# Encoder layer: new order of the memory attention loop, the w_f fold and the gate branches

## What was changed

The diff does the following. In the memory loop VectorE scales the outputs of unit i-3 before it copies the projection of unit i out of PSUM. TensorE issues the scores before the projection, and the first two projections at steps 62 and 64 of the neighbourhood attention instead of 64 and 65. The banks are dealt out anew. The exponential of a bias table is taken in four pieces, at the last four steps of the head pair before. The load of `w_mq` stands behind the last table load instead of ahead of it. The fold of `w_f` moves from behind the column transform into the last two iterations of the memory loop, and VectorE copies it out instead of ScalarE. The gates take the branches in the order 0, 2, 1, so that the Fourier branch comes last.

```diff
-                if hp == 2:
-                    e.wait_ge(v_qz, 8)
-                    e.dma_start(out=wmq, in_=wmq_d).then_inc(d_wmq, 16)
+            e.wait_ge(v_qz, 8)
+            e.dma_start(out=wmq, in_=wmq_d).then_inc(d_wmq, 16)
...
             def query_projection(i):
                 h, tb = i // 4, i % 4
-                if i == 0:
-                    e.wait_ge(a_e, SB[64])
+                if i < 2:
+                    e.wait_ge(a_x, 31 + i)
                     e.wait_ge(d_wmq, 16)
-                if i >= 2:
+                else:
                     e.wait_ge(m_cp, i - 1)
                 for k in range(8):
-                    ins = e.matmul(ps[i % 2][:], ...)
+                    ins = e.matmul(ps[5 + i % 2][:], ...)
                 ins.then_inc(p_mq, 1)
+
+            def fold_wf(q):
+                m, half = q // 2, q % 2
+                if q == 0:
+                    e.wait_ge(d_wf, 16)
+                    e.wait_ge(d_cwf, 16)
+                if q < 2:
+                    e.wait_ge(m_cp, 15 + q)
+                else:
+                    e.wait_ge(v_wf, q - 1)
+                for n, (g, i) in enumerate(FOLD[m]):
+                    ins = e.matmul(ps[5 + q % 2][:], lhsT=cwf[:, i, :], rhs=wf[:, g, half * 512:(half + 1) * 512], ...)
+                ins.then_inc(p_wf, 1)
...
-                if s in (64, 65):
-                    query_projection(s - 64)
+                if s in (62, 64):
+                    query_projection((s - 62) // 2)
...
             for i in range(18):
-                if 2 <= i < 16:
-                    query_projection(i)
                 m, h = i - 2, (i - 2) // 4
                 if i >= 2:
                     e.wait_ge(v_mq, m + 1)
                     if m >= 1:
                         e.wait_ge(a_me, 2 * m)
                     for c in range(2):
-                        e.matmul(ps[3 + c][:], lhsT=kmT[...], rhs=mqb[m % 2], ...).then_inc(p_ms, 1)
+                        e.matmul(ps[c][:], lhsT=kmT[...], rhs=mqb[m % 2], ...).then_inc(p_ms, 1)
+                if 2 <= i < 16:
+                    query_projection(i)
+                if i >= 16:
+                    for q in (4 * (i - 16), 4 * (i - 16) + 1):
+                        fold_wf(q)
                 if 1 <= i < 17:
...
+                if i >= 16:
+                    for q in (4 * (i - 16) + 2, 4 * (i - 16) + 3):
+                        fold_wf(q)
...
             for q in range(20):
                 b, (m, c0, _) = q // 5, ZUSE[q % 5]
                 if q == 0:
-                    e.wait_ge(m_cp, 16)
+                    e.wait_ge(v_wf, 8)
+                elif q == 2:
                     e.wait_ge(m_ln, 16)
...
-            e.wait_ge(d_wf, 16)
-            e.wait_ge(d_cwf, 16)
-            for q in range(8):
-                m, half = q // 2, q % 2
-                z_taken(e, 12 + q)
-                for n, (g, i) in enumerate(FOLD[m]):
-                    ins = e.matmul(ps[(12 + q) % 8][:], lhsT=cwf[:, i, :], rhs=wf[:, g, half * 512:(half + 1) * 512], ...)
-                ins.then_inc(p_wf, 1)
...
-            def bias_exp(hp):
-                e.wait_ge(d_nab[hp % 2], 16 * (hp // 2 + 1))
-                e.activation(out=nab[hp % 2], in_=nab[hp % 2], func=AF.Exp).then_inc(a_nab, 1)
-
-            bias_exp(0)
+            def bias_exp(hp, piece):
+                if piece == 0:
+                    e.wait_ge(d_nab[hp % 2], 16 * (hp // 2 + 1))
+                c = slice(*((0, 7), (7, 14), (14, 20), (20, 26))[piece])
+                e.activation(out=nab[hp % 2][:, c, :], in_=nab[hp % 2][:, c, :], func=AF.Exp).then_inc(a_nab, 1)
+
+            for piece in range(4):
+                bias_exp(0, piece)
...
-                if s in (8, 28, 44):
-                    bias_exp({8: 1, 28: 2, 44: 3}[s])
+                if s // 16 < 3 and s % 16 >= 12:
+                    bias_exp(s // 16 + 1, s % 16 - 12)
...
+            def store_wf(q):
+                m, half = q // 2, q % 2
+                e.wait_ge(p_wf, q + 1)
+                e.tensor_copy(out=Wf2[:, m, half * 512:(half + 1) * 512], in_=ps[5 + q % 2][:]).then_inc(v_wf, 1)
+
             for i in range(19):
+                if i >= 3:
+                    m = i - 3
+                    h, tb = m // 4, m % 4
+                    e.wait_ge(p_mo, m + 1)
+                    e.wait_ge(a_mx, m + 1)
+                    e.tensor_tensor(out=omT[...], in0=ps[3][:], in1=mtf[2 + m % 2], op=ALU.mult).then_inc(v_mo, 1)
                 if i < 16:
...
-                    e.tensor_copy(out=mtq[i % 3], in_=ps[i % 2][:]).then_inc(m_cp, 1)
-                if i >= 3:
-                    m = i - 3
-                    h, tb = m // 4, m % 4
-                    e.wait_ge(p_mo, m + 1)
-                    e.wait_ge(a_mx, m + 1)
-                    e.tensor_tensor(out=omT[...], in0=ps[5][:], in1=mtf[2 + m % 2], op=ALU.mult).then_inc(v_mo, 1)
+                    e.tensor_copy(out=mtq[i % 3], in_=ps[5 + i % 2][:]).then_inc(m_cp, 1)
+                if i >= 16:
+                    for q in {16: (0, 1), 17: (4, 5), 18: (6, 7)}[i]:
+                        store_wf(q)
                 if 1 <= i < 17:
...
+                if i == 16:
+                    store_wf(2)
+                    store_wf(3)
```

More of the change, by code:

```diff
@@ L246, in build @@
         a_ml, a_mx, v_mo = sem("a_ml"), sem("a_mx"), sem("v_mo")
-        d_wf, d_cwf, p_wf, a_wf = sem("d_wf"), sem("d_cwf"), sem("p_wf"), sem("a_wf")
+        d_wf, d_cwf, p_wf, v_wf = sem("d_wf"), sem("d_cwf"), sem("p_wf"), sem("v_wf")
         d_wg, d_wout = [sem("d_wg%d" % i) for i in range(2)], sem("d_wout")
@@ L260, in build, with z_bank, gate_banks @@
         ZUSE = [(0, 0, "a"), (1, 0, "v"), (2, 64, "v"), (2, 0, "v"), (3, 64, "a")]
+        def z_bank(q):
+            return ps[(q + 5) % 8]
+        BR = (0, 2, 1)
+        def gate_banks(idx):
+            return ps[(2 * idx + 1) % 8], ps[(2 * idx + 2) % 8]
         def z_taken(e, q):
@@ L380, in ff_bank, with out_bank, sums_bank @@
         def ff_bank(g):
-            return ps[(g + 2) % 8]
+            return ps[(g + 3) % 8]
+        def out_bank(w):
+            return ps[1 + w % 6]
+        def sums_bank(tb):
+            return ps[(7, 0)[tb % 2]]
         def merged_mul(idx):
@@ L494, in query_projection @@
                 h, tb = i // 4, i % 4
-                if i == 0:
-                    e.wait_ge(a_e, SB[64])
+                if i < 2:
+                    e.wait_ge(a_x, 31 + i)
                     e.wait_ge(d_wmq, 16)
-                if i >= 2:
+                else:
                     e.wait_ge(m_cp, i - 1)
                 for k in range(8):
-                    ins = e.matmul(ps[i % 2][:], lhsT=wmq[:, k, h * 128:(h + 1) * 128], rhs=h_rows(k, 8 * tb, 8), start=(k == 0), stop=(k == 7))
+                    ins = e.matmul(ps[5 + i % 2][:], lhsT=wmq[:, k, h * 128:(h + 1) * 128], rhs=h_rows(k, 8 * tb, 8), start=(k == 0), stop=(k == 7))
                 ins.then_inc(p_mq, 1)
+            def fold_wf(q):
[8 more added lines that the diff above has]
+                for n, (g, i) in enumerate(FOLD[m]):
+                    ins = e.matmul(ps[5 + q % 2][:], lhsT=cwf[:, i, :], rhs=wf[:, g, half * 512:(half + 1) * 512], start=(n == 0), stop=(n == len(FOLD[m]) - 1))
+                ins.then_inc(p_wf, 1)
             e.wait_ge(f_ln, NU1)
@@ L523, in tensor_prog @@
                     row_transform(s // 2)
+            e.wait_ge(a_e, SB[64])
             e.wait_ge(a_ot, 64)
@@ L536, in tensor_prog @@
                     for c in range(2):
-                        e.matmul(ps[3 + c][:], lhsT=kmT[:, h, c * 128:(c + 1) * 128], rhs=mqb[m % 2], start=True, stop=True).then_inc(p_ms, 1)
+                        e.matmul(ps[c][:], lhsT=kmT[:, h, c * 128:(c + 1) * 128], rhs=mqb[m % 2], start=True, stop=True).then_inc(p_ms, 1)
+                if 2 <= i < 16:
[3 more added lines that the diff above has]
+                        fold_wf(q)
                 if 1 <= i < 17:
@@ L549, in tensor_prog @@
                         e.wait_ge(a_me, 2 * m + c + 1)
-                        ins = e.matmul(ps[5][:], lhsT=vm[:, c, h * 128:(h + 1) * 128], rhs=pt[(2 * m + c) % 4], start=(c == 0), stop=(c == 1))
+                        ins = e.matmul(ps[3][:], lhsT=vm[:, c, h * 128:(h + 1) * 128], rhs=pt[(2 * m + c) % 4], start=(c == 0), stop=(c == 1))
                     ins.then_inc(p_mo, 1)
                     for c in range(2):
-                        ins = e.matmul(ps[6][:], lhsT=ones, rhs=pt[(2 * m + c) % 4], start=(c == 0), stop=(c == 1))
+                        ins = e.matmul(ps[4][:], lhsT=ones, rhs=pt[(2 * m + c) % 4], start=(c == 0), stop=(c == 1))
                     ins.then_inc(p_md, 1)
+                if i >= 16:
+                    for q in (4 * (i - 16) + 2, 4 * (i - 16) + 3):
+                        fold_wf(q)
             e.wait_ge(d_tab, 16)
@@ L566, in tensor_prog @@
                     e.wait_ge(a_me, 32)
-                elif q == 5:
+                elif q == 6:
```

(77 more changed lines are left out.)

## The program it belongs to

```python
h = rmsnorm(x, norm1_g)
z = h @ w_in          # NA q/k/v | Fourier input | memory q | 3 branch gates
qa, ka = rmsnorm(na_q), rmsnorm(na_k)
y_na = neighbourhood_attention_2d(qa, ka, va, na_rpb) @ w_na_o   # 8 heads x 64
y_f = Re(fft2(f_u)) @ w_f                                        # over positions and group channels
qm = rmsnorm(m_q); km, vm = rmsnorm(mem_k), mem_v                # 4 heads x 128, 256 memory tokens
y_mem = softmax(qm @ km.T * scale) @ vm @ w_mem_o
merged = sig(g_na) * y_na + sig(g_f) * y_f + sig(g_mem) * y_mem
x = x + merged @ w_out
x = x + relu(rmsnorm(x, norm2_g) @ w_ff1) ** 2 @ w_ff2
```

## The kernel as it stood

| | us |
|---|---|
| time, median of 3 runs (1171.58 to 1172.41) | 1172.16 |
| time of the profiled execution | 1170.61 |
| its span, slowest core | 1169.1 |
| TensorE busy in the span | 1091.0 (93%) |
| ScalarE busy, VectorE busy | 545.0 (47%), 570.6 (49%) |
| 150 to 300 us (neighbourhood attention): TensorE, ScalarE busy | 133.00, 119.81 |
| 345 to 360 us (memory loop): TensorE, ScalarE busy | 10.84, 11.24 |
| one iteration of the memory loop (starts 340.75 and 345.39) | 4.64 |
| granted TensorE clock at 300 to 315, 345 to 360, 390 to 405 us | 0.96, 1.00, 0.81 |

### Profiler output for the unedited kernel

The page is one execution under the profiler, slowest core; times in us unless marked ns, Lnnn a source line. Parts: engine busy times, 40 slices in busy tenths (PEclk is TensorE's granted clock), DMA queues, the critical chain, the costliest instruction groups (busy, mean ns, idle before and its releaser), DMA issues.

```text
span 1169.1 us, 18495 instructions; the slowest of 8 cores (1163.3 to 1169.1 us)
## 1 busy us (share of the span) xinstructions
PE 1091.0 (93%) x5854; PEld 532.5 (46%) x5854; DVE 570.6 (49%) x994; ACT 545.0 (47%) x973; POOL 41.5 (4%) x59
## 2 busy tenths in 40 slices
PE   2899998898877799999999999999999999999998
PEld 1344455665523544444444444444444444444443
DVE  1567866675634534444444457353433425161707
ACT  2688778877677632222222244524233342515060
POOL 0000000000022100000000000000000000000000
PEclk9999999998999899999999999999999999999999
DMA  8846631242290282212210280021303030303007
GB/s 183 192 141 211 174 76 35 51 74 49 49 227 18 73 144 37 37 36 37 37 37 1 85 204 1 1 44 29 68 5 72 1 73 1 73 1 73 1 1 288
DMA packets 27708, 85.86 MB, mean 73 GB/s; under 512 B 2528, under 2 KB 14944, under 8 KB 21600
## 3 DMA queue, kind: packets, MB, share of 16 engines
q0 software_dynamic: 7504, 40.11, 19.6%
q1 hardware_dynamic: 20112, 44.57, 11.8%
HBM read 110.10 MB, written 12.58 MB: 105 GB/s over the span
## 4 chain that ended last, share of the span: by engine, by line
PE 83%; issue 6%; ACT 4%; DVE 3%; DMA 3%; POOL 0%; ACTq 0%; DVEq 0%; SPq 0%; POOLq 0%
PE ps L676 19%; PE ps L664 19%; PE ps L605 14%; PE ps L641 5%; PE ps L614 5%; PE ps L453 3%; PE ps L426 2%; PE ps L611 2%; PE ps L433 2%; PE ps L501 2%; PE ps L471 2%; DMA arena<-nabias 1%; PE ps L484 1%; DMA arena<-xT 1%; ACT arena L757 1%
## 5 line engine op out<-in xcount | busy, mean ns | idle before, releaser
L1053 DVE TENSOR_TENSOR arena<-ps,arena 128x512 f32<-128x512 f32 x256 | 176.8, 692 | 255.7 <-PE ps L676 221.1
L664 PE MATMUL ps<-arena 128*128 128x512 bf16 x1024 | 222.6, 379 | 0.0
L676 PE MATMUL ps<-arena 128*128 128x512 bf16 x1024 | 222.3, 379 | 0.0
L850 ACT ACTIVATE arena<-ps 128x512 f32<-128x512 f32 x128 | 76.3, 596 | 242.6 <-PE ps L664 242.0
L605 PE MATMUL ps<-arena 128*128 128x512 bf16 x768 | 181.4, 379 | 0.8 <-ACT arena L806 0.8
L664 PEld LDWEIGHTS ps<-arena 128*128 128x128 bf16 x1024 | 100.4, 98 | 120.7
L676 PEld LDWEIGHTS ps<-arena 128*128 128x128 bf16 x1024 | 100.0, 98 | 121.0
L816 ACT ACTIVATE arena<-ps,vec 128x512 f32<-128x512 f32 x96 | 66.0, 688 | 179.5 <-PE ps L605 179.5
L1018 DVE TENSOR_TENSOR arena<-arena,ps 128x512 f32<-128x512 f32 x96 | 66.1, 688 | 137.0 <-PE ps L614 68.3
L605 PEld LDWEIGHTS ps<-arena 128*128 128x128 bf16 x768 | 75.1, 98 | 91.7 <-issue 1.3
L757 ACT ACTIVATE arena<-ps 128x512 bf16<-128x512 f32 (+1 forms) x184 | 86.0, 554 | 7.1 <-PE ps L471 6.5
(11 more groups left out here) (111 smaller groups left out, 951.5 us busy)
## 6 DMA issues: line engine op xcount, KB each, us to landing
arena<-xT SPq DMA_DIRECT2D x23, 1024.0 KB, 6.9
arena<-w_ff POOLq DMA_DIRECT2D x16, 1024.0 KB, 12.1
arena<-w_gate POOLq DMA_DIRECT2D x8, 1024.0 KB, 8.5
y<-arena SPq DMA_DIRECT2D x15, 512.0 KB, 2.9
xscratch<-arena SPq DMA_DIRECT2D x64, 64.0 KB, 2.0
arena<-xscratch SPq DMA_DIRECT2D x2, 2048.0 KB, 22.2
arena<-nabias POOLq DMA_DIRECT2D x4, 832.0 KB, 9.2
arena<-w_qkv POOLq DMA_DIRECT2D x3, 1024.0 KB, 14.5
```

The lines of the kernel that those rows point to most:

```text
L664: ins = e.matmul(ff_bank(g)[:], lhsT=w1s[s][:, k, fc * 128:(fc + 1) * 128], rhs=h2T[:, k, tb * 512:(tb + 1) * 512], start=(k == 0), stop=( ...
L676: ins = e.matmul(ff_bank(g)[:], lhsT=w2s[s][:, fc, d * 128:(d + 1) * 128], rhs=aTs[s][:, fc, tb * 512:(tb + 1) * 512], start=(fc == 0), st ...
L850: e.activation(out=t, in_=ff_bank(48 * grp + i)[:], func=AF.Relu).then_inc(a_rl, 1)
L1053: e.tensor_tensor(out=x1[tb][:, d, :], in0=ff_bank(g)[:], in1=x1[tb][:, d, :], op=ALU.add).then_inc(v_f2, 1)
```

## Forecast, written ahead of the run

The prediction took TensorE to bound the changed stretch, with ScalarE close behind in the neighbourhood attention. Its terms, +7.3 - 2.7 - 1.2 - 1.5 = +1.9 us, gave 1174.0 us, range 1168 to 1181.

## Measured

The kernel needs nearly the same time, 0.35% more.

The changed kernel takes 1176.38 us in the median (lowest 1175.17), against 1171.79 us before; the ratio is 1.0035, with a 95% interval of 1.0022 to 1.0048. The change makes the kernel slower by about 4 us. Two of its seven executions fell in a slower state of the chip; the ratio compares the others alone, whose median is 1176.01 us.

A forecast was written before the change was run, and what follows sets the result against it.

The forecast's parts named there:

- +7.3 (memory loop): Memory loop: period set at 5.03 us by sum to scores, scores and projection; fourteen periods make 70.4 us, adding 7.3 us.
- -2.7 (fold): Tail of the memory loop up to the column matmuls: with the fold moved there, 14.3 us for both, 2.7 us less.
- -1.2 (early projections): End of the neighbourhood attention: the two early projections fill idle time, about 1.2 us less.
- -1.5 us (bias exponential): Neighbourhood attention: pieces cost ScalarE more fixed time, but the late table load no longer holds it; some 1.5 us less.
- The late table: Bias exponential: the fourth table's late load no longer holds ScalarE; TensorE had waited 4.25 us once for it.
- The strongest way to the other side: Memory loop: recurrence shorter than read, ScalarE's six activations set about 4.2 us a period; kernel near 1163 us; faster 0.18.

## Afterwards

### Why the prediction was right in the sign and its terms were wrong in size

The forecast was 1174.0 us with a range of 1168 to 1181, as a sum of +7.3 (memory loop), -2.7 (fold), -1.2 (early projections) and -1.5 us (bias exponential), +1.9 in all. Measured were 1176.4 us, 4.6 above the median before, and inside the range.

**The main cause of the slowdown is that the projection was put behind the scores and ahead of the next sum matmul.** The scores of an iteration need the normalised queries, and those need the sum of the iteration before. With the projection between scores and sum, its 1.73 us lie in a ring: an iteration of the memory loop went from 4.64 to 5.30 us, and the fourteen periods from 63.1 to 77.8 us. With only the projection put back ahead of the scores, and all else as changed, an iteration took 4.08 us and the kernel 1156.0 us: 20.4 us below the changed kernel and 15.5 below the kernel before. With the sum put ahead of the projection and the scores left first, the kernel took 1167.18 us: that opens this ring, but the sum then waits for GpSimd's square of what the projection of the iteration before delivered, and an iteration takes 4.74 us.

**The mechanism was forecast, the size was half.** The loop was to add 7.3 us and added 14.7. Two terms were missing:
- The ring was added up as 5.03 us: 2.86 from sum to scores, 0.43 for the scores, 1.74 for the projection. The 2.86 us were read in the first iteration before the change, and the first iteration after it has them again (313.86 to 316.72). In the steady loop the same leg is 3.15 us (365.20 to 368.35), so an iteration takes 5.30 us: 13 x 0.27 = 3.5 us. About 0.1 us of the leg is VectorE's multiply running into GpSimd's square (0.85 instead of 0.75 us); the rest is 0.08 us more ahead of the multiply and 0.11 us more behind it, and the cause of these was not isolated.
- The clock was taken as full. In the first period the scores and the projection took 4.22 us instead of 2.17, at a granted clock of 0.55: 2.1 us, and this on all eight cores. In the middle of the loop the clock fell once more on three cores, the slowest among them: 1.3 us. Another 0.4 us are one longer block between VectorE and GpSimd and 0.2 us one late exponential. Together these are, but for rounding, the 7.4 us between 14.7 and 7.3.

**The bias term was the largest miss beside the loop: 1.5 us forecast, 7.7 measured.** With both bias edits alone the kernel gained 7.7 us, with the load order alone 5.7, with the pieces alone 6.5. Two steps were wrong:
- "The pieces cost ScalarE more fixed time" was charged to the kernel. ScalarE does spend more, about 3.7 us in four pieces of 0.8 to 1.0 us instead of 3.0 us in one. But it was idle for 30 of the 150 us of this stretch, and with the pieces alone the steps around the second and third of the four tables took 1.3 and 1.1 us less. TensorE's output matmuls wait as long as before, 0.96 and 0.84 us in two steps instead of 1.8 in one; the gain lies in the steps around, and why it comes there was not isolated.
- The late table was priced by its wait. With the load order alone the wait fell from 4.25 to 1.82 us, 2.4 us less, but the steps around it took 4.6 us less: the lower clock behind the long wait (granted 0.50 for 5 us) cost nearly as much again.

That the forecast of the kernel came near is luck: the miss of the loop (7.4 us too little) and that of the bias part (6.2 us too little gained) nearly cancel.

**The fold gave 1.6 us, 2.7 were forecast.** The way of it was as forecast: the last two stores stand behind the last scaling in VectorE's queue, and TensorE waits 2.26 us for them before the column transform. From the fifteenth sum to the column transform 14.3 us were laid out, and 14.3 it is on all eight cores. What the layout did not have is that on the slowest core the column transform itself took 11.1 us instead of 10.0, with a 0.44 us wait in it and a granted clock of 0.85, where it was 0.88 before. This term was read from the traces and not run alone. The cores scatter by more than it is worth (the fifteenth sum to the gates: 25.3 to 27.1 us before on the six cores whose rows are complete, 23.2 to 25.9 after); their means, 26.2 and 24.5, are 1.7 apart.

**The early projections** were to fill idle time, 1.2 us. The traces show 0.8 us on some cores and a loss on others. From the outputs of the fifth last step to the first sum it is 13.85 us on every core of the changed kernel. Before, it was 14.6 to 14.7 on the four cores whose first projection ran at the lower clock (3 us instead of 1.9), the slowest core among them, and 13.3 on the other four. In return TensorE now waits 2.54 us ahead of the first sum instead of 1.75, and the slow first period of the loop, which no core of the kernel before shows, comes right behind this wait. So this part may have cost more than it gave; it was not run alone.

**The strongest way to the other side** was that the loop falls to ScalarE's six activations, about 4.2 us an iteration, and the kernel to 1163 us. That did not happen here, since the ring is real. With the projection ahead of the scores the iteration fell to 4.08 us and the kernel to 1156.0, but not onto ScalarE: it still waited 0.57 us for the scores in each iteration, and what closes that loop is projection, scores, the first exponential, outputs.

**Scaling the outputs first** does nothing with TensorE's new order: with VectorE's old order put back the kernel took 1176.39 us, and the wait of 1.90 us ahead of the scores became one of 1.67 us ahead of the outputs. With TensorE's old order it looks different: there the wait of 1.24 us for the scaling is gone, and the first fifteen sums span 57.7 us instead of 63.1. The banks changed there too, so the share of VectorE's order was not isolated.

### What to carry to other kernels

When a wait is taken out of a loop by moving work, list the rings first: which result of one iteration does the next need, and which instructions stand between, those counted that are there only because an engine works in order. Long work (here a 1.73 us projection) belongs where the ring waits for other engines, and not between the two ends that close it. A long instruction on an engine with slack in each step can be worth cutting and spreading over the steps: here that alone gave 6.5 us. And a change of several parts should be timed part by part: here the parts ahead of the loop and behind it gave 8.6 and 1.6 us, and the loop took 14.7.

### What the runs showed of the hardware

VectorE's normalising multiply has two inputs in SBUF, GpSimd's square runs in SBUF as well, and they hold each other up. VectorE's timeline of the kernel after:

```profile
338.92 1.21 DVE L1032 SCALAR_TENSOR_TENSOR arena<-arena,vec 128x512 bf16<-128x512 f32 x1 [0.58 <-ACT arena L816]
344.57 0.85 DVE L1032 SCALAR_TENSOR_TENSOR arena<-arena,vec 128x512 bf16<-128x512 f32 x1 [0.94 <-ACT arena L816]
350.14 0.75 DVE L1032 SCALAR_TENSOR_TENSOR arena<-arena,vec 128x512 bf16<-128x512 f32 x1 [1.21 <-ACT arena L816]
```

And GpSimd's:

```profile
338.54 1.04 POOL L360 TENSOR_TENSOR arena<-arena 128x512 bf16<-128x512 f32 x1 [4.61 <-DVE arena L1022]
...
343.84 1.04 POOL L360 TENSOR_TENSOR arena<-arena 128x512 bf16<-128x512 f32 x1 [4.26 <-DVE arena L1022]
```

The square ends at 339.58 and 344.88; the multiply ends at 340.13 and 345.42, 0.55 and 0.54 us later, however early it began. It takes 0.75 us where the square is all but done. The other way round, in the run with the sum ahead of the projection, the multiply begins before the square, keeps its 0.74 us, and the square takes 1.35 us instead of 1.04. The Trainium skill's page "SBUF — State Buffer", section "Who interferes with whom", says that a VectorE instruction with two SBUF inputs contends with a GpSimd instruction that reads SBUF, that the shared port pair is an exclusive lock, and, of VectorE's two-port modes, that whoever issues first has the pair for the whole instruction. The trace agrees: the constant 0.54 to 0.55 us behind the end of the square is what a full block would give, less a fixed part that the multiply seems to run through while it waits, by estimate 0.2 us (0.75 - 0.55).

The clock fell in a loop whose TensorE waits were all under 2.6 us: after waits of 2.54 and 2.48 us (granted 0.55 in that stretch), and once after one of 2.07 us (0.83). The waits of 1.90 us in most other iterations did not lower it (1.00 from 357.75 to 394.84 us), and neither did one of 2.25 us, behind which the eight projection matmuls kept their 1.89 us:

```profile
340.38 0.59 PE L564 MATMUL ps<-arena 128*128 128x512 bf16 x2 [2.25 <-DVE arena L1032]
340.81 1.89 PE L515 MATMUL ps<-arena 128*128 128x512 bf16 x8
```

So the length of the wait alone does not tell it here. After the wait of 1.75 us ahead of the first sum of the kernel before, the clock stayed full (1.00 from 322.48 to 385.57 us). The Trainium skill's page "TensorE: Matmul & The Clock Gate", section "HAM oscillation — how this bites in real kernels", shows a kernel that loses its clock in each wait for data and pays for the cold start every time; here the loss came in two periods of the loop, and nothing tells from the order of the work why in those.
